# Attention of a hybrid decoder: the scan norm's wait, the prompt heads' softmax factors, and slot 0's scan part in the output projection

## The chip, the cores and the metric

The kernel runs on one core of one Trainium2 chip. The metric is the device time in microseconds (us) of one execution. Engines are TensorE (PE), VectorE (DVE), ScalarE (ACT), GpSimd (POOL) and SyncE (SP); each works through its own list of instructions in order, and they wait for each other on named semaphores.

## The reference, cut to what matters

The program is one inference step of a two-layer decoder for a prompt of 256 tokens and eight samples of four tokens each (32 rows), 288 token columns in all, with shared weights. The model width is 2048. Half of the mixer (1024 columns) is a state-space scan with a gated output, the other half is attention with eight query heads of 128 columns, two key/value heads and three branches: compressed blocks, selected blocks and a sliding window. Each half has its own norm, and one output projection takes both:

```python
def dense_gqa(q, k, v, dist, valid):
    s = jnp.einsum('...tkgd,...skd->...kgts', q, k).astype(jnp.float32) * HEAD_DIM ** -0.5
    s = s - alibi_slopes()[:, :, None, None] * dist[..., None, None, :, :]
    p = masked_softmax(s, valid[..., None, None, :, :])
    o = jnp.einsum('...kgts,...skd->...tkgd', p.astype(v.dtype), v)
    return o, p
...
def mix_output(ssm_y, gates, o_cmp, o_slc, o_win, p):
    bsz, t_len = ssm_y.shape[:2]
    attn = gates[..., 0:1] * o_cmp + gates[..., 1:2] * o_slc + gates[..., 2:3] * o_win
    attn = attn.reshape(bsz, t_len, ATTN_WIDTH).astype(ssm_y.dtype)
    h = jnp.concatenate([rmsnorm(ssm_y, p['norm_ssm_out']), rmsnorm(attn, p['norm_attn_out'])], axis=-1)
    return h @ p['w_out']
```

The softmax divides by its row sum, so a probability's factor is its branch's gate over that sum. After the mixer comes a gated feed-forward part (`swiglu_ffn`) of width 5632. Everything is float32.

## The kernel before, in words

Both layers run the same code, the second 1637 us after the first. The lines below are those of the profile.

**The heads' loop (PE L1113 to L1142).** The eight prompt heads go in pairs, a and b_. For a head, `scores` (L1075) multiplies queries with the keys of the three branches; on DVE `prompt_bias` (L1965) adds the distance term and finds the row maxima; on ACT `prompt_exp` (L1491) takes the exponentials and their sums; on DVE `prompt_scale` (L1969) turns sums and gates into six factors by four short dependent steps and multiplies the three tiles of probabilities p1 (2x256 columns), p0 (2x128) and pc (2x15); PE transposes them (`turn_p`, L1087), ACT copies the transposes out of the banks (`turned`, L1499), and PE forms the weighted sums (`weigh`, L1098), which DVE copies out (`prompt_out`). Between these steps PE multiplies the samples' queries with key groups (`half_group`, `keys`, L1047), whose banks DVE empties (`keys_out`, L1906). The loop runs three times over i (L1139), with the scores of the next pair ahead of the transposes of this one. Before it PE sums the squares of the scan's output (`z_sum`) into bank 3, which `weigh` writes later, and it waits ahead of the loop for DVE's variance (`sn_var`, L1138). Heads 6 and 7 have their scores in the loop; their transposes and sums come later.

**The samples' value loop (PE L1188 to L1230).** For each sample b, 0 to 7, PE multiplies the transposed probabilities with 16 blocks of pages and with four of window rows (the fifth chunk, n == 4). SP and POOL load the pages and SP the window rows (`window_values`, L599) in the fixed order of L609 to L628, each load after the buffer that it fills is free (`vring_free`). Into the loop are put: transposes of heads 6 and 7 after b = 1 and 2, their `weigh` after b = 3, the sums of the attention norm after b = 4 (L1219), and after b = 5 and 6 `early_half` (L1169), which multiplies the scan half of the first block of output columns of slot 1 in unsplit float32. The weights of slot 1 (row 1 of `w_out`, 2 MB) are loaded by SP after it has waited for all heads' sums (L620 to L622).

**The output projection (L1253 and on).** Eight rows of `w_out` go through two slots. A product is split into three fast ones (`half`, L1238): ACT rounds half a row (`high`, L1539) into WH, DVE takes the rest (`low_half`, L2090) into WL, and the input is split alike (`high_x`, L1550, and `low_x`, L2065; parts 0 and 1 are the scan's, 2 and 3 the attention's). One half is 48 matmuls. Slot 0 has both halves in split form, slot 1 in its first round only the attention half. The second half's low part, once done, frees the slot (`freed`) for the next row. Ahead of it stand the turned outputs of the samples (`turn_o`), the squares of the samples' attention (`as_sq`), their sum on PE (`as_stat`) and their norm on DVE.

## Time and profile before

| | us |
|---|---|
| median of three runs | 3293.6 (3292.68 to 3297.05) |
| profiled execution | 3289.5 |
| its span | 3288.0 |
| PE busy | 3143.3 (96%) |
| DVE busy | 1822.1 (55%) |
| ACT busy | 1203.5 (37%) |
| POOL busy | 351.0 (11%) |

The profiled execution is one more execution than the three; its span is what the records cover. The attention stretch of the first layer, from the heads' loop to the output projection, lies at about 530 to 691 us of the span, that of the second at 2167 to 2327. The busy share of PE is an average over the span: outside of these stretches PE is nearly always busy, and within them it is not. PEclk and clock mean the clock that TensorE was granted as a share of 2.4 GHz.

### The profile page before, as it was taken

What the parts mean: (1) busy time and instruction counts of PE and PEld (TensorE: products, weight loads), DVE (VectorE), ACT (ScalarE), POOL (GpSimd) and SP (SyncE); (2) the same over time, 40 slices, a digit from 0 to 9 for tenths busy, and PEclk for the clock granted to TensorE, in tenths of its full rate; (3) what the DMA queues carried; (4) which work ended last, traced back from release to release, by engine and by line L of the source; (5) the groups of instructions that cost most, each with busy time, mean ns of one, the idle gap of its engine ahead of it and who ended that gap; (6) DMA issues with size and microseconds to landing.
All of it is one profiled execution on the core that took longest, in us unless ns stands there. A gap on an engine that the chain in (4) does not pass through costs nothing. (4 is left out here: it accounts for less than half of the span.)

```text
span 3288.0 us, 56737 instructions
## 1 busy us (share of the span) xinstructions
PE 3143.3 (96%) x22022; PEld 2831.2 (86%) x22022; DVE 1822.1 (55%) x2446; ACT 1203.5 (37%) x1485; POOL 351.0 (11%) x698
## 2 busy tenths in 40 slices
PE   7999998799999999999999999987999999999998
PEld 5776776589999999999967777765899999999998
DVE  6886565645444444444468856566554444444454
ACT  3112553434333333333331135534333333333333
POOL 3002234500000000000030022344000000000000
PEclk9999999999999999999999999999999999999999
DMA  5346357844444444444244363678444444444443
GB/s 218 148 153 247 113 188 242 284 187 154 168 164 157 174 153 175 158 153 170 111 170 174 140 243 114 204 244 291 167 164 154 173 158 162 170 156 162 168 154 131
DMA packets 139791, 576.66 MB, mean 175 GB/s; under 512 B 22082, under 2 KB 87747, under 8 KB 114275
## 3 DMA queue, kind: packets, MB, share of 16 engines
q1 hardware_dynamic: 109890, 472.27, 39.5%
q0 software_dynamic: 28128, 81.40, 7.4%
q10 hardware_dynamic: 1600, 20.84, 1.6%
q8 instruction: 90, 1.47, 0.2%
q14 instruction: 83, 0.67, 0.1%
HBM read 566.89 MB, written 24.18 MB: 180 GB/s over the span
## 5 line engine op out<-in xcount | busy, mean ns | idle before, releaser
L1248 PE MATMUL banks<-normed_hi,weights_hi 128*128 128x288 f32 x4224 | 1250.9, 296 | 6.5 <-DVE ffn_hidden L1629 3.4
L1248 PE MATMUL banks<-normed_lo,weights_hi 128*128 128x288 f32 x4224 | 1246.1, 295 | 0.0
L1248 PE MATMUL banks<-normed_hi,weights_lo 128*128 128x288 f32 x4224 | 1241.9, 294 | 0.0
L1629 DVE TENSOR_TENSOR weights_lo<-weight_slots,weights_hi 128x2048 fp32r<-128x2048 f32 x294 | 673.7, 2291 | 955.6 <-ACTq L1548 950.3
L1545 ACT ACTIVATE weights_hi<-weight_slots 128x2048 fp32r<-128x2048 f32 x292 | 559.2, 1915 | 1052.7 <-PE banks L1248 1050.6
L1248 PEld LDWEIGHTS banks<-normed_hi,weights_hi 128*128 128x128 f32 x4224 | 791.5, 187 | 8.6 <-issue 4.8
L1248 PEld LDWEIGHTS banks<-normed_hi,weights_lo 128*128 128x128 f32 x4224 | 795.7, 188 | 0.0
L1248 PEld LDWEIGHTS banks<-normed_lo,weights_hi 128*128 128x128 f32 x4224 | 793.1, 188 | 0.0
L816 PE MATMUL banks<-normed,weight_slots 128*128 128x288 f32 x1664 | 415.4, 408 | 0.0
L816 PEld LDWEIGHTS banks<-normed,weight_slots 128*128 128x128 f32 x1664 | 312.4, 190 | 97.2 <-issue 14.6
L1015 PE MATMUL banks<-conv_high,conv_weights 128*128 128x508 f32 x1024 | 332.9, 406 | 17.0 <-DVE conv_low_b L1629 10.2
L449 DVE TENSOR_TENSOR arena<-arena 128x256 f32<-128x256 f32 (+9 forms) x560 | 268.6, 480 | 53.6 <-ACT arena L1305 9.3
L1015 PEld LDWEIGHTS banks<-conv_high,conv_weights 128*128 128x128 f32 x1024 | 193.2, 191 | 71.6 <-DVE conv_low_b L1629 17.0
L1469 ACT ACTIVATE conv_high<-arena 128x512 fp32r<-128x512 f32 x256 | 158.0, 628 | 173.8 <-PE banks L1015 173.6
L390 POOL DMA_DIRECT2D arena<-in_cache_cmp x256 | 137.6, 538 | 289.2 <-issue 248.2
L1248 PE MATMUL banks<-mixed_hi,weights_hi 128*128 128x288 f32 x480 | 144.4, 301 | 6.9 <-DVEq L2098 6.9
L1248 PE MATMUL banks<-mixed_lo,weights_hi 128*128 128x288 f32 x480 | 142.9, 298 | 0.0
L1248 PE MATMUL banks<-mixed_hi,weights_lo 128*128 128x288 f32 x480 | 142.5, 297 | 0.0
L1629 DVE TENSOR_TENSOR conv_low_a<-arena,conv_high 128x512 fp32r<-128x512 f32 x128 | 86.5, 690 | 73.4 <-ACT conv_high L1469 72.1
L1629 DVE TENSOR_TENSOR conv_low_b<-arena,conv_high 128x512 fp32r<-128x512 f32 x128 | 87.6, 691 | 69.1 <-ACT conv_high L1469 67.8
L1305 ACT ACTIVATE projected<-banks 128x576 f32<-128x576 f32 x26 | 16.9, 651 | 287.7 <-PE banks L816 287.7
L640 POOL DMA_DIRECT2D arena<-in_ssm_b x8 | 6.0, 750 | 1025.4 <-issue 1016.0
(346 smaller groups left out, 2933.8 us busy)
## 6 DMA issues: line engine op xcount, KB each, us to landing
weight_slots<-in_w_gu SPq DMA_DIRECT2D x88, 2048.0 KB, 8.2
weight_slots<-in_w_down SPq DMA_DIRECT2D x44, 2048.0 KB, 8.2
weight_slots<-in_w_in SPq DMA_DIRECT2D x26, 2048.0 KB, 9.5
arena<-in_cache_cmp SPq DMA_DIRECT2D x256, 128.0 KB, 4.4
arena<-in_cache_cmp POOLq DMA_DIRECT2D x256, 128.0 KB, 4.6
weight_slots<-in_w_out SPq DMA_DIRECT2D x16, 2048.0 KB, 8.4
out_win_kept<-in_win_rows ACTq DMA_DIRECT2D x32, 508.0 KB, 8.1
weight_slots<-in_w_glu SPq DMA_DIRECT2D x8, 1024.0 KB, 6.7
```

The lines of the kernel that those rows point to most:

```text
L390: eng.dma_start(AR[:, o:o + 256], T["cache_cmp"][bass.ds((lay * 160 + page) * 2 + k, 1)] .rearrange("a p x -> p (a x)")).then_inc(S[f"raw{ ...
L449: return eng.tensor_tensor(out, a, b, op)
L640: pool.dma_start(BNQ[q % 2].rearrange("p r j x -> p r (j x)"), row("ssm_b", lay).rearrange("p (r y) -> p r y", r=2)[:, :, 256 * q:256 * q ...
L816: mm = pe.matmul(PS[s][:, m, 0:TOK], WR[:, s, c, 128 * m:128 * m + 128], hc(c), start=c == 0, stop=c == KC - 1)
L1015: mm = pe.matmul(acc, w, x, start=i == hf == 0 and x is hi and w is wh, stop=i == 15 and hf == 1 and x is lo)
L1248: mm = pe.matmul(out, wt[:, buf, col], x[:, rhs + c, :], start=begin and c == 0 and i == 0, stop=(hf == 1 if end is None else end) and c = ...
L1305: act.activation(dst, src, ACT.Copy).then_inc(S[sem], by)
L1469: act.activation(HRG[:, n % 4, :].rearrange("p (g x) -> p g x", x=16), RAW[u % 2][:, :, i, :], ACT.Copy)\
L1545: w = act.activation(WH[:, hf ^ flip, :], WR[:, s, 8 * hf:8 * hf + 8, :].rearrange("p a b -> p (a b)"), ACT.Copy)
L1629: return dve.tensor_tensor(out, a, b, op)
```

## The change

First, the wait for `sn_var` moves from ahead of the heads' loop to the first `weigh`. `prompt_scale` becomes two: `prompt_factor` on DVE waits for both heads of a pair, makes the factors of both in one chain and multiplies p1 alone; `prompt_scale` on ACT multiplies p0 and pc by activations with a scale per row, and it is what signals `p_ready`. The semaphore `sw_max` becomes `row_stats`, which counts DVE's factor steps too.

Second, `weigh` of heads 6 and 7 moves from after b = 3 to after b = 2, the two early halves from after b = 5 and 6 to after b = 4 and 5. The load of row 1 into slot 1 moves from SP to ACT, behind the `turned` of heads 6 and 7, with the same waits.

Third, the scan half of slot 0's first block is multiplied unsplit by `first_half`: four matmuls ahead of the sum of the samples' squares, twelve behind it. Only attention halves of the first rows of the two slots are split, each into its own buffer, so the swaps of the buffers (`flip`) go, and the count of split units before the feed-forward part falls from 15 to 14. On DVE the order becomes: low part of slot 0's weights, the samples' norm, low parts of the attention's input, low part of slot 1's weights, release of slot 1, release of slot 0 once `first_half` is through, low parts of the scan's input.

```diff
-                sp.wait_ge(S["po_done"], NQ)
-                sp.wait_ge(used[1], J_OUT // 2)
-                sp.dma_start(slot(1), row("w_out", lay * 8 + 1)).then_inc(full[1], 16)
...
+                    if n == 0:
+                        pe.wait_ge(S["sn_var"], 1)
...
-                pe.wait_ge(S["sn_var"], 1)
...
-                    if b == 3:
                         weigh(6, a, 1)
                         weigh(7, b_, 1)
                     if b == 4:
...
                             pe.wait_ge(S["an_sq"], c + 1)
                             pe.matmul(bank(5)[:, 0:SEQ], ones, SQ[:, c % 2, 0:SEQ], start=c == 0, stop=c == SC - 1)\
                                 .then_inc(S["an_stat"], 1)
+                        early_half(0)
                     if b == 3:
                         pe.drain().then_inc(S["o_done"], 1)
                     if b == 5:
-                        early_half(0)
+                        early_half(1)
                         turn_o(0)
-                    if b == 6:
-                        early_half(1)
                 pe.drain().then_inc(S["o_done"], 1)
                 turn_o(4)
 
+                def first_half(m, cs):
+
+                    for c in cs:
+                        mm = pe.matmul(PS[0][:, m, 0:TOK], WR[:, 0, c, P * m:P * m + P], HC[:, c, :], start=c == 0, stop=False,
+                                       skip_group_check=True)
+                    return mm
+
+                pe.wait_ge(S["o_kept"], 2)
+                pe.wait_ge(full[0], 16 * (J_OUT // 2 + 1))
+                first_half(0, range(4))
                 pe.wait_ge(S["as_sq"], 1)
                 pe.matmul(bank(5)[:, SEQ:TOK], ones, SQ[:, 1, 0:SMP], start=True, stop=True).then_inc(S["as_stat"], 1)
+                first_half(0, range(4, SC))
+                first_half(1, range(SC)).then_inc(S["as_stat"], 1)
...
-                out_slot(0, 0, flip=0)
-                pe.wait_ge(S["x_lo"], 4)
-                half(2, 0, 0, [PS[1][:, m, 0:TOK] for m in range(2)], 8, 8, False, hi=MH, lo=ML, end=True)
+                pe.wait_ge(S["x_lo"], 2)
+                for s in range(2):
+                    half(s, 0, s, [PS[s][:, m, 0:TOK] for m in range(2)], 8, 8, False, hi=MH, lo=ML, end=True)
...
+                def prompt_scale(n, h):
+
+                    act.wait_ge(S["row_stats"], (2, 3, 4, 6)[n // 2])
+                    for c, v in ((2, h.p0[:, 0]), (3, h.p0[:, 1]), (4, h.pc[:, 0]), (5, h.pc[:, 1])):
+                        act.activation(v, v, ACT.Copy, scale=h.d[:, c:c + 1])
+                    act.drain().then_inc(S["p_ready"], 1)
...
+                    for j, h in enumerate(HEADS):
+                        prompt_scale(2 * i + j, h)
                     for j, h in enumerate(HEADS):
                         turned(2 * i + j, h)
...
+                    prompt_scale(6 + j, h)
+                for j, h in enumerate(HEADS):
                     turned(6 + j, h)
+                act.wait_ge(S["po_done"], NQ)
+                act.wait_ge(used[1], J_OUT // 2)
+                act.dma_start(WR[:, 1, :, :].rearrange("p a b -> p (a b)"),
+                              T["w_out"][bass.ds(lay * 8 + 1, 1)].rearrange("a p x -> p (a x)")).then_inc(full[1], 16)
...
-                for n in range(2):
-                    high_x(n, "sn_normed", 4 * n + 4)
-                high(0, F_OUT, 0, flip=0)
+                for s in range(2):
+                    act.wait_ge(full[s], F_OUT)
+                    act.activation(WH[:, s, :], WR[:, s, 8:16, :].rearrange("p a b -> p (a b)"), ACT.Copy)
+                    act.drain().then_inc(S["wh_ready"], 1)
                 norm_root(act, "as", 1, NV[:, 0, SEQ:TOK], NR[:, 0, SEQ:TOK])
                 for n in range(2, 4):
                     high_x(n, "as_normed", 4 * n - 4)
+                for n in range(2):
+                    high_x(n, "sn_normed", 4 * n + 4)
...
-                def prompt_scale(n, h):
-                    dve.wait_ge(S["p_exp"], n + 1)
-                    f = h.d
+                def prompt_factor(n):
+
+                    dve.wait_ge(S["p_exp"], n + 2)
+                    f = SM[:, 0:32].rearrange("p (j x) -> p j x", j=2)[:, :, 8:14]
+                    gates_ = GR[:, 0:2, 3 * n:3 * n + 6].rearrange("p t (j c) -> p t j c", j=2)
                     dve.tensor_scalar(f, f, TINY, None, ALU.max)
                     dve.drain()
                     dve.reciprocal(f, f)
                     dve.drain()
-                    tt(f[:, 0:2], f[:, 0:2], GR[:, 1, bass.ds(3 * n + 1, 2)], ALU.mult)
-                    tt(f[:, 2:4], f[:, 2:4], GR[:, 0, bass.ds(3 * n + 1, 2)], ALU.mult)
-                    tt(f[:, 4:6], f[:, 4:6], GR[:, 0:2, bass.ds(3 * n, 1)].rearrange("p t a -> p (t a)"), ALU.mult)
+                    tt(f[:, :, 0:2], f[:, :, 0:2], gates_[:, 1, :, 1:3], ALU.mult)
+                    tt(f[:, :, 2:4], f[:, :, 2:4], gates_[:, 0, :, 1:3], ALU.mult)
+                    for t in range(2):
+                        tt(f[:, :, 4 + t], f[:, :, 4 + t], gates_[:, t, :, 0], ALU.mult)
                     dve.drain()
-                    for c, (v, w) in enumerate(((h.p1, 256), (h.p0, 128), (h.pc, NCMP_P))):
-                        tt(v, v, f[:, 2 * c:2 * c + 2].unsqueeze(2).to_broadcast([P, 2, w]), ALU.mult)
-                    dve.drain().then_inc(S["p_ready"], 1)
+                    for h in HEADS:
+                        tt(h.p1, h.p1, h.d[:, 0:2].unsqueeze(2).to_broadcast([P, 2, 256]), ALU.mult)
+                    dve.drain().then_inc(S["row_stats"], 1)
...
-                    prompt_scale(2 * i, a)
-                    prompt_scale(2 * i + 1, b_)
+                    prompt_factor(2 * i)
...
-                low_x(0)
...
+                def low_only(s):
+
+                    dve.wait_ge(S["wh_ready"], s + 1)
+                    tt(WL[:, s, :], WR[:, s, 8:16, :].rearrange("p a b -> p (a b)"), WH[:, s, :].bitcast(F32), ALU.subtract)
+                    dve.drain().then_inc(S["wl_ready"], 1)
+
+                low_only(0)
                 norm_all(dve, "as", lambda c: HC[:, SC + c, SEQ:TOK], lambda c: HC[:, SC + c, SEQ:TOK], C_NATT, SC, stat=5,
                          sums=1, cols=slice(SEQ, TOK))
-                low_half(0, 0, 1, flip=0)
-                low_x(2)
-                low_x(3)
+                for n in range(2, 4):
+                    low_x(n)
+                low_only(1)
+                dve.drain().then_inc(freed[1], 1)
+                dve.wait_ge(S["as_stat"], 2)
+                dve.drain().then_inc(freed[0], 1)
+                for n in range(2):
+                    low_x(n)
```

## Rows read from the trace of the kernel before

**Rows 1.** Page part 4, chain that ended last: shares of the span by engine.
```profile
PE 39%; DVE 5%; DMA 1%; DVEq 1%; issue 1%; SPq 1%; ACT 1%; PEld 0%; ACTq 0%; PEldq 0%
```

**Rows 2.** PE in order of time, second layer's heads' loop: start, us, operation, idle before.
```profile
2205.10 1.93 PE L1055 MATMUL banks<-projected,arena 128*32 128x256 f32 x16 [6.64 <-DVE squares_var L731]
...
2211.93 0.31 PE L1091 MATMUL banks<-consts,weight_slots 128*128 128x128 f32 x1
...
2212.93 1.07 PE L1055 MATMUL banks<-arena 128*32 128x256 f32 x16
...
2228.16 1.62 PE L1055 MATMUL banks<-projected,arena 128*32 128x256 f32 x16 [1.80 <-DVEq L1913]
```

**Rows 3.** DVE in order of time, second layer.
```profile
2204.58 0.46 DVE L731 TENSOR_SCALAR squares_var<-banks 128x288 f32<-128x288 f32 x1
...
2215.99 1.14 DVE L1951 SCALAR_TENSOR_TENSOR weight_slots<-consts,banks 128x512 f32<-128x512 f32 x2 [0.16 <-PE banks L1095]
...
2222.77 0.24 DVE L1972 TENSOR_SCALAR smalls<-smalls 128x6 f32<-128x6 f32 x1
...
2223.73 1.13 DVE L1629 TENSOR_TENSOR weight_slots<-weight_slots,smalls 128x512 f32<-128x512 f32 x3
...
2232.86 1.14 DVE L1951 SCALAR_TENSOR_TENSOR weight_slots<-consts,banks 128x512 f32<-128x512 f32 x2 [1.91 <-PE banks L1095]
...
2330.40 2.28 DVE L1629 TENSOR_TENSOR weights_lo<-weight_slots,weights_hi 128x2048 fp32r<-128x2048 f32 x1
```

**Rows 4.** DVE in order of time, first layer.
```profile
567.50 0.46 DVE L731 TENSOR_SCALAR squares_var<-banks 128x288 f32<-128x288 f32 x1
...
579.88 1.14 DVE L1951 SCALAR_TENSOR_TENSOR weight_slots<-consts,banks 128x512 f32<-128x512 f32 x2 [0.16 <-PE banks L1095]
...
595.11 1.14 DVE L1951 SCALAR_TENSOR_TENSOR weight_slots<-consts,banks 128x512 f32<-128x512 f32 x2 [0.21 <-PE banks L1095]
```

**Rows 5.** Windows: us; busy of PE, PEld, DVE, ACT, POOL; PEclk, DMA share, GB/s.
```profile
2285.00:2290.00 5.00, 2.27 (x25) 1.70 (x26) 0.00 (x0) 0.00 (x0) 3.61 (x7) 1.00 1.07 359
...
2325.00:2330.00 5.00, 2.18 (x9) 2.21 (x10) 4.33 (x12) 1.22 (x3) 0.00 (x0) 0.50 0.00 0
```

**Rows 6.** PE in order of time, value loop of both layers.
```profile
2275.41 0.33 PE L1091 MATMUL banks<-consts,weight_slots 128*128 128x128 f32 x1
...
2287.72 0.65 PE L1193 MATMUL banks<-arena 128*32 128x128 f32 x16 [2.87 <-DMA arena<-in_win_v]
...
651.52 1.07 PE L1193 MATMUL banks<-arena 128*32 128x128 f32 x16 [4.92 <-DMA arena<-in_win_v]
```

**Rows 7.** The chain in order of time, value loop: start, us, what.
```profile
2285.79 10.55 DMA arena<-in_win_v
```

**Rows 8.** PE in order of time, output projection (two records per float32 matmul).
```profile
2304.64 4.15 PE L1176 MATMUL banks<-normed,weight_slots 128*128 128x288 f32 x16
...
2327.82 0.58 PE L1248 MATMUL banks<-mixed_hi,weights_hi 128*128 128x288 f32 x1 [3.16 <-DVEq L2098]
...
2348.83 0.40 PE L1248 MATMUL banks<-mixed_hi,weights_hi 128*128 128x288 f32 x1 [0.20 <-DVEq L2098]
```

**Rows 9.** ACT in order of time, second layer.
```profile
2200.43 0.39 ACT L1494 ACTIVATE weight_slots<-weight_slots,smalls 128x128 f32<-128x128 f32 x1
...
2205.16 0.29 ACT L1494 ACTIVATE weight_slots<-weight_slots,smalls 128x15 f32<-128x15 f32 x1
...
2274.32 1.28 ACT L727 ACT_TABLE_LOAD   x1
```

**Rows 10.** SP's DMA issues in order of time, second layer.
```profile
2292.81 0.33 SPq L622 DMA_DIRECT2D weight_slots<-in_w_out  x1
```

**Rows 11.** DMA issues of two windows: KB each, median us from issue to landing.
```profile
weight_slots<-in_w_out SPq DMA_DIRECT2D x1, 2048.0 KB, 8.7
...
weight_slots<-in_cmp_w ACTq DMA_DIRECT2D x2, 1024.0 KB, 7.9
```

**Rows 12.** Page part 5: ACT's rounding of half a row, mean of all.
```profile
L1545 ACT ACTIVATE weights_hi<-weight_slots 128x2048 fp32r<-128x2048 f32 x292 | 559.2, 1915 | 1052.7 <-PE banks L1248 1050.6
```

More of the change, by code:

```diff
@@ L1251, in half, with out_slot @@
                     mm.then_inc(S["split_used"], 1)
-                def out_slot(s, i, flip=1):
+                def out_slot(s, i):
                     pe.wait_ge(S["out_evac"], 2 * i + s + 1)
                     for hf in range(2):
-                        pe.wait_ge(S["x_lo"], 2 * hf + 2)
-                        half(4 * i + 2 * s - flip, hf, hf ^ flip, [PS[s][:, m, 0:TOK] for m in range(2)], 8, 8 * hf, hf == 0,
+                        pe.wait_ge(S["x_lo"], 4)
+                        half(4 * i + 2 * s - 2, hf, hf, [PS[s][:, m, 0:TOK] for m in range(2)], 8, 8 * hf, hf == 0,
                              hi=MH, lo=ML)
@@ L1282, in gate_up @@
                                 pe.wait_ge(S["fn_normed"], 4 * hf + 4)
-                                half(U_GU + 8 * i + 4 * m + 2 * s, hf, 1 - hf, [PS[2 * m + s][:, t, 0:TOK] for t in range(2)], 8, 8 * hf, hf == 0)
+                                half(U_GU + 8 * i + 4 * m + 2 * s, hf, hf, [PS[2 * m + s][:, t, 0:TOK] for t in range(2)], 8, 8 * hf, hf == 0)
                                 if first and m == s == hf == 0:
@@ L1294, in down @@
                         for hf in range(2):
-                            half(U_DN + 2 * DR * r + 2 * j, hf, 1 - hf, [bank(m)[:, 0:TOK] for m in range(8)], 2, 2 * hf, begin and hf == 0,
+                            half(U_DN + 2 * DR * r + 2 * j, hf, hf, [bank(m)[:, 0:TOK] for m in range(8)], 2, 2 * hf, begin and hf == 0,
                                  (lambda m: pe.wait_ge(S["down_evac"], 4 * r + m // 2 + 1)) if begin and hf == 0 else None)
@@ L1538, in _, with high @@
                 norm_root(act, "an", 1, NV[:, 0, 0:SEQ], NR[:, 0, 0:SEQ])
-                def high(s, full_, u, hidden_=None, halves=range(2), flip=1):
+                def high(s, full_, u, hidden_=None, halves=range(2)):
                     for hf in halves:
@@ L1572, in fn_square @@
                     w.then_inc(S["x_hi"], 1)
-                act.wait_ge(full[1], F_OUT)
-                act.wait_ge(S["split_used"], 3)
-                act.activation(WH[:, 0, :], WR[:, 1, 8:16, :].rearrange("p a b -> p (a b)"), ACT.Copy)
-                act.drain().then_inc(S["wh_ready"], 1)
                 fn_square(0)
@@ L1580, in _ @@
                     for s in range(2):
-                        high(s, F_OUT + 16 + 16 * i, 4 * i + 3 + 2 * s)
+                        high(s, F_OUT + 16 + 16 * i, 4 * i + 2 + 2 * s)
                         fn_square(2 * i + s + 1)
@@ L2053, in _ @@
                     prompt_max(h)
-                for j, h in enumerate(HEADS):
-                    prompt_scale(6 + j, h)
+                prompt_factor(6)
                 norm_recip(dve, "sn", 1, NV[:, 0, :], NR[:, 0, :], NV[:, 1, :])
@@ L2113, in out_add @@
                 def out_add(j, s):
[L2114 removed]
+                    dve.wait_ge(S["split_used"], 2 * j + 2 if j else 3)
                     v = XT[:, bass.ds(2 * j, 2), :]
@@ L2133, in _ @@
                 for j in range(7):
-                    if j == 0:
-                        dve.wait_ge(S["wh_ready"], 3)
-                        tt(WL[:, 0, :], WR[:, 1, 8:16, :].rearrange("p a b -> p (a b)"), WH[:, 0, :].bitcast(F32), ALU.subtract)
-                        dve.drain().then_inc(S["wl_ready"], 1)
-                        dve.drain().then_inc(freed[1], 1)
-                    elif j < 6:
-                        low((j + 1) % 2, 2 * j + 1)
-                    else:
-                        low(1, 13)
+                    if j:
+                        low((j + 1) % 2, 2 * j)
                     out_add(j, j % 2)
```

24 lines of the change are left out of this document (10 added, 14 removed).

## The prediction

> **What bounds the kernel now.** I read the page's chain that ended last first [rows 1]: TensorE (PE) carries 39 points of the half that is listed, and most of that is the output and feed-forward matmuls, which the change leaves alone. So the change can only pay in the attention stretch of each of the two layers, some 160 us, where PE waits for others. In order of time, three things set the end there.
>
> First the heads' loop (prompt heads in pairs). PE stands 6.64 us for the scan norm's variance and 1.80 us in the second pair [rows 2]; VectorE (DVE) is nearly gapless. From one pair's second bias step to the next pair's it takes 2232.86 - 2215.99 = 16.87 us [rows 3], in the first layer 595.11 - 579.88 = 15.23 us [rows 4].
>
> Then the samples' value loop (eight samples, b = 0 to 7). The transfers are full there, 359 GB/s at a share of 1.07 [rows 5], and PE waits for window rows: 2.87 us for b = 3 in the second layer, 4.92 us in the first [rows 6]. The chain runs through the window load of b = 4, issued at 2285.79 and landed 10.55 us later [rows 7].
>
> Last the step into the output projection: PE starts at 2327.82 after 3.16 us of idle, and the second load into slot 0 (row 2) starts to be multiplied at 2348.83 [rows 8]. Before that the stretch 2325 to 2330 runs at a granted clock of 0.50, that is 1.2 GHz [rows 5].
>
> **Part 1: the wait, the joint factors, the scaling on ScalarE (ACT).** The moved wait lets one key group and two score steps run some 5 us earlier, but the first transposes need both heads' probabilities, so what counts is when these are ready. Removed on DVE: two scalings per pair, each 2223.73 + 1.13 - 2222.77 = 2.09 us and 0.1 of drain, 4.3 together [rows 3]. Added: one chain of short steps, 0.96 us as before (2222.77 to 2223.73) plus about 0.1 for a fourth product and 0.1 of signal, then two products of 512 columns; three of 512, 256 and 30 take 1.13 [rows 3], so two are 1.45 by columns. Together 2.5 with the drain, and DVE gains 1.8 per pair. On ACT come four copies with a scale per head: an exp of 128 columns is 0.39 us [rows 9], four at most 1.6; two have 15 columns and starts overlap, so I take 1.1 with the drain, 2.2 a pair. They stand ahead of the evacuation of the transposes on ACT, which needs the transposes anyway; nothing else queues behind them.
>
> First pair: the second head's last exp starts at 2205.16 [rows 9] and ends with its sum some 0.5 later; plus 2.5 and 2.2 the transposes start at 2210.3, now 2211.93 [rows 2]. Warm, the second bias step starts 1.7 earlier; the first layer's one stands 579.88 - 567.50 = 12.38 us behind the scan variance against 2215.99 - 2204.58 = 11.41 in the second [rows 3, 4], so 2.7 there. But PE now idles about 3 us before the transposes. If the clock falls as it did after the 6.64 us (16 products of a key group take 1.93 there and 1.07 later [rows 2], so 1.7 more for a group of 32, and 0.3 for transposes), 2.0 of that is gone.
>
> Second pair: 6.8 us from the bias step to the factors (now 2222.77 - 2215.99 [rows 3]), 2.5, the first head's 1.1, transposes 1.0 (2211.93 to 2212.93 [rows 2]), key group 1.9, transposes 1.0, signals 0.2: 14.5 against 15.2 and 16.9, so 0.7 and 2.4.
>
> Third pair: 1.8 of DVE, less 0.4 of waiting for a key group and 0.5 for the last weighted sum (both estimates from the second pair's order): 0.9.
>
> Sum warm: 4.3 in the first layer, 5.0 in the second. I take off 1.5 for the clock, nearer to its price than to nothing because the idle exceeds the 1.80 us after which the next group was slow too (1.62 for 16 products [rows 2]): **2.8 and 3.5**, with ends 2.3 and 5.0.
>
> **Part 2: the value loop.** The gain arrives here whole only if the transfers follow. At the start they do: the loop's own loads are issued from sample 0's end on, so earlier by about as much.
>
> Heads 6 and 7: the factors now wait for both exps, done when ACT loads its next table at 2274.32 [rows 9], and 2.5 + 1.1 later is 2277.9, where PE transposes at 2275.41 now [rows 6]: a new wait of 2.5 us. The weighted sums of both heads go ahead of sample 3, into the time that PE now waits. By PE alone the loop would take the idle of 4.92 and 2.87 [rows 6] less these 2.5, so 2.4 and 0.4, 1.4 in the mean beyond the start's gain. By the load of b = 4 it is the start's gain, plus or minus what happens to that load.
>
> SP no longer waits for the weighted sums before the row for slot 1 (issue at 2292.81 [rows 10]); the 2 MB row is issued by ACT right after them, some 5 us earlier against sample 4's load, on another queue. ACT waits there with only the attention norm's squares behind it, which need the same sums. The price of the collision: none if the load of b = 4 has landed, and 2.1 MB at 0.36 MB/us [rows 5] = 5.8 us if all of the row goes first. A 1 MB load issued by ScalarE earlier in the layer took 7.9 us [rows 11], about half of a full stream's rate. Against it stands that GpSimd's pages for sample 7, which wait for sample 3, come about 4 us later against this load (the time of the weighted sums, an estimate) and leave it the room. I let the two cancel: **0**, ends +2.4 and -5.8. The early half needs the row some 14 us after its issue, which 7.9 us for half the size just allows.
>
> Here the Trainium skill speaks against the change. Its page "DMA: Bandwidth & Descriptors", section "Issuing engines are not separate DMA queues", says that transfers from ScalarE, SyncE and GpSimd end on the same 16 engines and interleave, and that a second issuer saves only issue time. By that rule the earlier row takes its turns out of the window load, and the result is that of the third case below; the 7.9 us agree that a load on ACT's queue gets a share and no more.
>
> **Part 3: the scan part of slot 0 unsplit.** Added: 16 float32 matmuls of 288 columns, at an early half's 4.15 us for eight [rows 8] 8 us, half of them ahead of the samples' norm's end, in PE's idle time. Removed: one split half of 48 matmuls. Three halves, 144 matmuls, lie between 2327.82 and 2348.83 [rows 8], 21.0 us with about 1.5 for the slow clock: 0.135 us each, 6.5 a half. Also removed are the high and low parts of the scan output that PE waited for.
>
> The new order, by estimate from the steps of before: the loop ends at 2319.8; turned outputs 2321.7, four matmuls and the norm's sum 2324.0, the rest 2329.9. DVE: squares summed 2323.5, one low part of the weights (2.28 [rows 3]), norm 2.7, and then, behind ACT's rounding, two low parts of the attention input: 2331.9. PE then multiplies two halves in 13.0 us: 2344.9, 3.9 earlier than 2348.83.
>
> But row 2 can't be there. Slot 0 is released after the second low part of the weights, 2331.9 + 2.28 and signals = 2334.5, while it was 2330.40 + 2.28 and signals. The load takes 8.7 [rows 11], rounding on ACT 1.9 [rows 12], the low part on DVE 2.3, signals 0.1: 2347.5. PE waits 2.6 for it. So **1.3 us** a layer; the ends are 0 (the load takes a window load's 10.55) and 3.9 (it doesn't bind). The wait also covers a slow clock after the 2 us idle at 2330.
>
> **Sum.** 2.8 + 3.5 + 0 + 2 x 1.3 = 9.0 us with rounding. The profiled execution took 3289.5 us (span 3288.0, 1.5 around it), 4.1 below the median of the three; the difference is taken off the median: 3293.6 - 9.0 = **3284.6 us**.
>
> **The rivals.** A: the loop is PE's, the load of b = 4 lands in time, and the heads' loop stays warm: 4.65 + 1.4 + 1.3 a layer, 14.7 us, **3278.9**. For it: the relief from GpSimd's pages; against it: 10.55 us for a window load of some 0.5 MB in a full stream.
>
> B: the clock takes the heads' loop's gain in both pairs: the lower end 2.3 less 0.8 for slow transposes in the second, plus 1.3 a layer, 5.6 us, **3288.0**. For it: a slow group after each idle stretch like the new one [rows 2]; against it: in the first layer the two pairs' distance is 1.6 us shorter at the same work.
>
> C, the other side: in the value loop the row on ACT's queue goes ahead of the load of b = 4. Place: the last window chunk of sample 4. It costs up to 5.8 us and, since PE then idles some 6 us, another 1.2 for a cold clock in the norm's sums. It turns the sum negative once it exceeds 3.15 + 1.3 = 4.45 us a layer; at 7.0 each layer loses 2.55, **3298.7**; more where the first pair is cold too.
>
> D: it does not do what it says, the stretch stays bound by loads alone: slot 1's row and sample 4's load end the loop when they do now, 2 x 1.3, **3291.0**.
>
> **How the numbers follow.** Forecast (3280.5 to 3288.5) 0.45, A 0.15, B 0.13, C 0.15, D 0.12. A measurement of this kernel tells 0.2%, 6.6 us, from no change; the line is at 3287.0. Faster: 0.37 of the forecast, all of A, 0.05 of B: 0.57. Slower (over 3300.2): 0.07 of C. Counting C's cold variant and the spread of the three runs (3292.7 to 3297.1) I give 0.11 to slower and 0.32 to the same. The range goes from A, less the spread of runs, 3276, to just short of C, 3297.
>
> **What would show it.** Right: transposes of the first pair at 5.8 us behind the scan variance; 14 to 15 us between the second bias steps of two pairs; about 2.5 us of idle before head 6's transposes; the window load of b = 4 still about 10 us after its issue; PE waiting 2 to 3 us for row 2 with a slot 0 load issued 2 us after PE began the split half. Wrong: if that wait is missing, part 3 is worth 3.9; if sample 4 waits over 4 us for its window, C decides; if the first key group behind the first transposes takes 1.9 us for 16 products, B.

## The result and the profile after

The changed kernel takes 3273.2 us (median of four runs, 3267.8 to 3273.6) against 3293.1 (four runs, 3290.6 to 3297.1): the ratio is 0.994, with an interval of 0.9926 to 0.9954. That is 20 us less, about twice the forecast of 9.0 and below its range. The profiled executions differ by 15.9 us (3273.6, span 3272.1; before 3289.5, span 3288.0).

I split each layer's attention into three stretches, read from PE's rows: *heads*, the heads' loop (from the key group with 0.61 us of idle ahead of it to sample 0's first product), *loop*, the samples' value loop (from there to the second group of turned outputs), and *step*, the step into the output projection (from there to the first product of row 2). Before: 72.6, 54.3, 28.6 us in the first layer and 72.9, 52.7, 28.2 in the second. After: 70.6, 50.8, 25.9 and 70.6, 50.1, 26.2. The gain lies in all three, and the largest part is in the one where the forecast had nothing.

The chain that ended last, by engine (answers to [rows 1]); SP's queue falls from 1% to 0%:
```profile
PE 39%; DVE 5%; DVEq 1%; DMA 1%; issue 1%; ACT 1%; ACTq 1%; PEld 0%; SPq 0%; PEldq 0%
```
PE in order of time, second layer, from the heads' loop to the output projection (answers to [rows 2, 6, 8]). Each line has the start, the length in us, the operation, and in brackets the idle before it and what ended it:
```profile
2185.89 1.07 PE L1052 MATMUL banks<-weight_slots,arena 128*32 128x256 f32 x16 [0.61 <-DVEq L1935]
...
2191.21 1.07 PE L1052 MATMUL banks<-projected,arena 128*32 128x256 f32 x16 [1.89 <-DVEq L1935]
...
2201.19 0.47 PE L1088 MATMUL banks<-consts,weight_slots 128*128 128x128 f32 x1 [4.42 <-ACTq L1519]
...
2203.08 1.94 PE L1052 MATMUL banks<-arena 128*32 128x256 f32 x16
...
2206.17 0.33 PE L1088 MATMUL banks<-consts,weight_slots 128*128 128x128 f32 x1
...
2266.38 0.33 PE L1088 MATMUL banks<-consts,weight_slots 128*128 128x128 f32 x1 [3.23 <-ACTq L1519]
...
2306.57 1.08 PE L1181 MATMUL banks<-consts,arena 128*128 128x32 f32 x8 [0.89 <-DVEq L2097]
2307.49 2.19 PE L1235 MATMUL banks<-normed,weight_slots 128*128 128x288 f32 x8
...
2309.70 6.07 PE L1235 MATMUL banks<-normed,weight_slots 128*128 128x288 f32 x24
2317.88 0.40 PE L1256 MATMUL banks<-mixed_hi,weights_hi 128*128 128x288 f32 x1 [2.11 <-DVE mixed_lo L1651]
...
2332.73 0.40 PE L1256 MATMUL banks<-mixed_hi,weights_hi 128*128 128x288 f32 x1 [0.27 <-DVEq L2118]
```
The 6.64 us for the variance are gone and 4.42 for ACT's scaled probabilities have come. Behind them the key group takes 1.94 us for its first 16 products, and the granted clock (PEclk, here the number ahead of the last two) is 0.54:
```profile
2201.00:2206.00 5.00, 4.81 (x40) 2.72 (x40) 2.57 (x7) 1.22 (x4) 3.97 (x8) 0.54 1.07 349
```
In the value loop the one wait of size is the new one, 3.23 us ahead of head 6's transposes at 2266.38 (3.44 in the first layer); none for a window row is left. DVE in the heads' loop (answers to [rows 3]):
```profile
2195.46 0.46 DVE L728 TENSOR_SCALAR squares_var<-banks 128x288 f32<-128x288 f32 x1
...
2207.37 1.14 DVE L1973 SCALAR_TENSOR_TENSOR weight_slots<-consts,banks 128x512 f32<-128x512 f32 x2 [1.38 <-PE banks L1092]
...
2221.83 1.14 DVE L1973 SCALAR_TENSOR_TENSOR weight_slots<-consts,banks 128x512 f32<-128x512 f32 x2 [0.15 <-PE banks L1092]
```
From the variance to the second bias step it is 11.91 us (11.41 before), from there to the next pair's 14.46 (16.87 before; in the first layer 14.46 against 15.23). The issues, SP's and then ACT's (answers to [rows 10]):
```profile
2272.06 8.58 SPq L605 DMA_DIRECT2D arena<-in_win_v  x2
```
```profile
2277.27 0.34 ACTq L1554 DMA_DIRECT2D weight_slots<-in_w_out  x1
```
Sample 4's window is the first of the two at 2272.06; row 1 leaves ACT 5.2 us behind it. The window lands after 9.0 us, the row after 10.2.

### The profile page after: what moved, and what is told of

Read it like the earlier page. It is cut to its first block and busy times, and to the rows that moved or that the text cites. A ratio compares the mean times of both kernels' runs of the same rounds, so it can differ in the third digit from the quotient of the medians.

```text
span 3272.1 us, 56643 instructions
## 1 busy us (share of the span) xinstructions
PE 3141.4 (96%) x21990; PEld 2827.9 (86%) x21990; DVE 1805.9 (55%) x2380; ACT 1217.1 (37%) x1547; POOL 350.9 (11%) x698
## 5 line engine op out<-in xcount | busy, mean ns | idle before, releaser
L1568 ACT ACTIVATE weights_hi<-weight_slots 128x2048 fp32r<-128x2048 f32 x288 | 551.5, 1915 | 1053.3 <-PE banks L1256 1050.5
L813 PEld LDWEIGHTS banks<-normed,weight_slots 128*128 128x128 f32 x1664 | 312.4, 190 | 97.2 <-issue 14.6
L1012 PE MATMUL banks<-conv_high,conv_weights 128*128 128x508 f32 x1024 | 331.4, 405 | 15.5 <-DVE conv_low_b L1651 10.2
L1012 PEld LDWEIGHTS banks<-conv_high,conv_weights 128*128 128x128 f32 x1024 | 192.2, 190 | 69.9 <-DVE conv_low_b L1651 17.0
L1256 PE MATMUL banks<-mixed_hi,weights_hi 128*128 128x288 f32 x448 | 134.1, 299 | 6.4 <-DVE mixed_lo L1651 4.2
L1256 PE MATMUL banks<-mixed_lo,weights_hi 128*128 128x288 f32 x448 | 132.8, 296 | 0.0
L1256 PE MATMUL banks<-mixed_hi,weights_lo 128*128 128x288 f32 x448 | 132.5, 296 | 0.0
```

The lines of the kernel that those rows point to most:

```text
L813: mm = pe.matmul(PS[s][:, m, 0:TOK], WR[:, s, c, 128 * m:128 * m + 128], hc(c), start=c == 0, stop=c == KC - 1)
L1012: mm = pe.matmul(acc, w, x, start=i == hf == 0 and x is hi and w is wh, stop=i == 15 and hf == 1 and x is lo)
L1256: mm = pe.matmul(out, wt[:, buf, col], x[:, rhs + c, :], start=begin and c == 0 and i == 0, stop=(hf == 1 if end is None else end) and c = ...
L1568: w = act.activation(WH[:, hf, :], WR[:, s, 8 * hf:8 * hf + 8, :].rearrange("p a b -> p (a b)"), ACT.Copy)
```

## The experiments

Each kernel was run beside the kernel before, whose median was 3289.7 us beside e1 to e4, 3291.9 beside e5 to e8, 3290.4 beside e9 to e12 and 3292.5 beside e13 to e16. Lengths are first layer / second layer in us, from one trace each; times are medians. "The window" of a sample is the load of its window rows.

| run | heads | loop | step | time |
|---|---|---|---|---|
| before, second trace (e13) | 72.9 / 72.5 | 54.1 / 55.7 | 28.8 / 29.4 | 3294.3 (one run) |
| changed (e1) | 70.2 / 70.1 | 50.1 / 52.6 | 26.1 / 26.2 | 3272.2 |
| part 1 undone (e2) | 72.6 / 72.7 | 58.5 / 58.9 | 25.7 / 25.8 | 3293.9 |
| part 2 undone (e3) | 70.1 / 70.0 | 51.9 / 52.4 | 25.8 / 26.2 | 3274.1 |
| part 3 undone (e4) | 70.5 / 70.1 | 50.8 / 51.5 | 28.5 / 29.6 | 3277.3 |
| row 1 on SP (e5) | 69.8 / 70.7 | 51.7 / 50.5 | 26.1 / 26.2 | 3273.4 |
| part 1 undone, row 1 on SP (e6) | 72.7 / 72.5 | 50.7 / 51.0 | 26.2 / 25.7 | 3278.0 |
| transposes inside (e7) | 70.5 / 70.1 | 58.3 / 58.6 | 26.1 / 25.8 | 3287.0 |
| the same, row 1 on SP (e8) | 70.6 / 70.0 | 50.1 / 50.0 | 26.2 / 25.7 | 3273.1 |
| before, pages held (e9) | 72.4 / 72.7 | 56.7 / 57.1 | 29.0 / 28.9 | 3295.2 |
| e8, slot 0 released earlier, pages held (e10) | 70.5 / 70.7 | 48.4 / 48.9 | 24.6 / 24.6 | 3267.9 |
| part 1 alone (e11) | 70.1 / 70.1 | 51.5 / 51.3 | 29.6 / 28.3 | 3279.0 |
| variance wait back (e12) | 71.1 / 71.5 | 51.5 / 51.5 | 26.2 / 26.1 | 3274.8 |
| changed, pages held (e14) | 70.1 / 70.1 | 50.1 / 50.4 | 25.9 / 26.2 | 3274.7 |
| e10 without the hold (e15) | 70.1 / 70.1 | 50.6 / 51.2 | 24.7 / 24.6 | 3268.8 |
| slot 0 released earlier (e16) | 70.7 / 69.9 | 50.1 / 51.7 | 26.2 / 26.2 | 3272.9 |

**The change once more** (no edit).

> The change once more, in more rounds. In the two profiled executions the changed kernel is 15.9 us shorter (spans 3288.0 and 3272.1), in the medians of the single runs 20.0 us. Theory 'a low draw': the profiled execution of before lies by chance some 4 us low, the true difference is that of the medians, 18 to 21 us, and the trace of before misses some of its usual waiting. Theory 'a high sample': the few runs of before were by chance high, and the difference is 15 to 17 us.

3272.2 against 3289.7, ratio 0.9941 (0.9928 to 0.9955): 17.6 us, between the ranges of the two theories. In the second layer PE waited for sample 4's window, which took 12.2 us, and that loop is the longest of the changed kernel's four:
```profile
2281.13 0.65 PE L1191 MATMUL banks<-arena 128*32 128x128 f32 x16 [2.28 <-DMA arena<-in_win_v]
```
Runs of before spread from 3279 to 3302 in the whole study.

**Part 1 undone.** The factors are made per head on DVE again and the wait goes back:
```diff
-                    if n == 0:
-                        pe.wait_ge(S["sn_var"], 1)
+                pe.wait_ge(S["sn_var"], 1)
...
-                    prompt_factor(2 * i)
+                    prompt_scale(2 * i, a)
+                    prompt_scale(2 * i + 1, b_)
```


> The changed kernel with part 1 alone undone (the scan norm's wait ahead of the heads' loop, factors per head and all three products on VectorE). In the traces the value loop starts 2.1 and 2.3 us earlier after the change, but TensorE then waits 3.4 and 3.2 us for the transposes of head 6, which did not wait before. Theory 'the value loop is TensorE's': undoing part 1 loses 4.4 and gives back up to 6.6, so the kernel is 0 to 3 us faster than the changed one. Theory 'the window loads set the loop's end': the wait is given back to the loads, and the kernel is about 4 us slower than the changed one. Trace: start of b = 0 some 2 us later than in the changed kernel, no wait ahead of head 6's transposes; the first theory has no waits of over 1 us for window rows, the second has 2 to 5 us at b = 3 or 4.

Neither theory: 3293.9, slower than before (1.0011, 1.0001 to 1.0021) and 22 us slower than the changed kernel. The wait for head 6 is gone as expected, but PE waits 9.39 and 10.61 us for sample 4's window. PE, the issues of SP and of ACT, and the landing times, second layer:
```profile
2300.63 1.08 PE L1190 MATMUL banks<-arena 128*32 128x128 f32 x16 [10.61 <-DMA arena<-in_win_v]
```
```profile
2284.40 0.34 ACTq L1542 DMA_DIRECT2D weight_slots<-in_w_out  x1
```
```profile
weight_slots<-in_w_out ACTq DMA_DIRECT2D x1, 2048.0 KB, 12.4
arena<-in_win_v SPq DMA_DIRECT2D x1, 512.0 KB, 15.9
```
Without the new wait the weighted sums come earlier, and row 1 leaves ACT 0.3 us ahead of the window's load (2284.68); in the first layer it leaves 2.5 us behind it, and the window takes 17.5 us.

**Part 2 undone.**
```diff
-                act.dma_start(WR[:, 1, :, :].rearrange("p a b -> p (a b)"),
+                sp.dma_start(slot(1), row("w_out", lay * 8 + 1)).then_inc(full[1], 16)
...
+                    if b == 3:
                         weigh(6, a, 1)
```


> The changed kernel with part 2 alone undone (weighted sums of heads 6 and 7 after b = 3, early halves after b = 5 and 6, row 1 loaded by SyncE after the weighted sums). In the traces the value loop gained 3.5 and 2.6 us beyond its earlier start. Theory 'part 2 made that': 6 us slower than the changed kernel or more, since the new wait of 3.3 us for head 6's transposes stays and the wait for the window rows of b = 3 comes back. Theory 'the earlier start brought the loads earlier': within 2 us of the changed kernel.

2 us slower, not clear of the noise: the second theory. The new wait for head 6 (3.55 and 3.24 us) stays, and the wait for sample 3's window does not come back beyond 0.7.

**Part 3 undone.**
```diff
-                first_half(0, range(4))
...
-                for s in range(2):
-                    half(s, 0, s, [PS[s][:, m, 0:TOK] for m in range(2)], 8, 8, False, hi=MH, lo=ML, end=True)
+                out_slot(0, 0, flip=0)
```


> The changed kernel with part 3 alone undone (slot 0's scan part split again). From the loop's end to the first product of row 2 the changed kernel needs 25.9 and 26.2 us, before 28.6 and 28.2. Theory 'part 3 gave 2.7 and 2.1': 4.8 us slower than the changed kernel. Theory of the prediction, that row 2 takes most of it back: 2.7 us slower. Theory 'the rest of the projection also gains': in the first layer another 0.75 us came behind row 2, so 5.5 us.

5.1 us slower, with the step 2.4 and 3.5 us longer than in e1. The prediction's 2.7 falls; between 4.8 and 5.5 the runs can't tell.

**Row 1 on SP, the rest as changed; then the same with part 1 undone.**
```diff
-                act.dma_start(WR[:, 1, :, :].rearrange("p a b -> p (a b)"),
+                sp.wait_ge(S["po_done"], NQ)
+                sp.wait_ge(used[1], J_OUT // 2)
+                sp.dma_start(slot(1), row("w_out", lay * 8 + 1)).then_inc(full[1], 16)
```


> The changed kernel, but row 1 is loaded by SyncE again, in its old place behind sample 4's window load and behind the wait for the weighted sums (these stay after b = 2). In the changed kernel row 1 leaves ScalarE 4.4 and 5.1 us behind sample 4's window load, so it is already behind it. Theory 'the new wait for head 6's transposes keeps the row behind the window load': the same as the changed kernel within 2 us, loop (sample 0's first product to the last turned outputs) 50 to 52.5 us. Theory 'the other queue gives the gain': 3 us slower or more, and the windows of samples 5 to 7 late.

> Part 1 undone as before, and row 1 back on SyncE; the weighted sums stay after b = 2 and part 3 stays. With part 1 undone the loop took 58.5 and 58.9 us, with 9.4 and 10.6 us of waiting for sample 4's window, and row 1 left ScalarE 2.5 us behind and 0.3 us ahead of that window's load, which landed 17.5 and 15.9 us later. Theory 'the collision of row 1 with that load makes the wait': without it the loop is 52 to 54 us and the kernel 9 to 13 us faster than with part 1 undone, some 3282 to 3285. Theory 'the earlier weighted sums make TensorE arrive early, and it waits for the same loads anyway': the waits stay and the kernel is within 3 us of 3294.

With part 1 the queue makes no difference (3273.4). Without it the queue alone makes 15.9 us (3278.0 against 3293.9), and the loop falls from 58.5 and 58.9 to 50.7 and 51.0. The collision is shown: the two kernels differ only in who issues row 1 (and, with it, in sample 5's window now standing behind the row in SP's list). In this kernel the loop is as short as in the changed one although no wait for head 6 stands in it: the weighted sums stand ahead of sample 3, and the wait for its window, 2.9 to 4.9 us in before, is gone. SP's issues in that kernel, and their landing:
```profile
2275.67 0.64 SPq L605 DMA_DIRECT2D arena<-in_win_v  x1
...
2277.70 0.33 SPq L622 DMA_DIRECT2D weight_slots<-in_w_out  x1
```
```profile
weight_slots<-in_w_out SPq DMA_DIRECT2D x1, 2048.0 KB, 14.0
arena<-in_win_v SPq DMA_DIRECT2D x1, 512.0 KB, 10.0
```
Here the row follows the window by 2.0 us, closer than the 2.5 that were too close on ACT's queue, and the window lands after 10.0 instead of 17.5. In the first layer it is 0.6 us and 7.9.

**Head 6's transposes inside sample 2, with row 1 on ACT and on SP.**
```diff
-                    if b == 1:
-                        turn_p(6, a)
...
                         mm.then_inc(S["vring_free"], 1)
+                        if b == 2 and n == 2:
+                            turn_p(6, a)
```


> The changed kernel with the transposes of head 6 moved from behind sample 1 into sample 2, behind its third block of pages; row 1 stays on ScalarE. TensorE's wait of 3.2 to 3.9 us for these transposes should fall to about 1. Theory 'the loop is TensorE's': 2 to 3 us a layer less, 4 to 6 in all, some 3267. Theory 'collision': the weighted sums end 2 to 3 us earlier, row 1 comes closer to sample 4's window load (4.4 to 5.1 us behind it now), the load lands after 13 us or more and TensorE waits for it: the gain is lost or it is slower, 3272 to 3280.

> The same with row 1 on SyncE behind sample 4's window load. Theory 'the loop is TensorE's': as the run before, 4 to 6 us less than the changed kernel. Theory 'collision': faster than the run before by the window wait that this saves, and 0 to 5 us faster than the changed kernel. If the window loads end late all the same, they bind by themselves: the same as the changed kernel.

The wait for head 6 falls to 1.3 to 1.7 us, the row leaves ACT 0.5 us behind the window's load in the second layer, the load takes 15.6, and PE waits:
```profile
2300.76 1.08 PE L1191 MATMUL banks<-arena 128*32 128x128 f32 x16 [9.58 <-DMA arena<-in_win_v]
```
14.8 us slower than the changed kernel (3287.0). With the row on SP that is gone (3273.1), but so is the gain. The wait for head 6 is 1.0 and 1.1 us there, and PE waits 1.8 us for sample 4's window and 0.8 for row 1 instead:
```profile
2278.02 0.64 PE L1194 MATMUL banks<-arena 128*32 128x128 f32 x16 [1.77 <-DMA arena<-in_win_v]
```
The loop is not PE's alone.

**The pages of sample 7 held, in the kernel before and in the changed one.**
```diff
                 for b in range(4, NB):
+                    if b == 7:
+                        pool.wait_ge(S["vwin0_full"], 48)
                     values(pool, b, "more")
```


> The kernel before with one added wait: GpSimd issues its eight pages of sample 7 (1 MB) only when sample 4's window has landed. Before, these pages leave 0.7 and 1.5 us ahead of that window's load, which then takes 11.4 and 10.5 us; in the changed kernel they leave 7.0 us behind it and it takes 9.0 to 12.2. Theory 'the value loop gained because these pages no longer go ahead of the window': the load takes 8 to 9 us, the loop 51 to 52 us instead of 54.3 and 52.7, the kernel 2 to 5 us faster. Theory 'the window load is late because it is issued late' (17.9 us after the loop's start, 15.6 in the changed kernel): the wait for the window stays within 1 us and so does the kernel.

> The changed kernel with the pages of sample 7 held until sample 4's window has landed. In the changed kernel they leave 7.0 us behind that window's load. Theory 'the pages no longer matter there': within 2 us of the changed kernel (3272 to 3273). Theory 'holding moves the load to sample 5's window and the pages, as in the kernel before': 3 to 5 us slower.

Both of e9's theories fall: 4.9 us slower than before. Sample 4's window does land after 10.2 and 8.4 us, but sample 5's is late (1.63 and 0.63 us), and the weighted sums behind waits of 3.9 and 3.8 us take 7.6 and 8.2 us. In the changed kernel the hold does nothing that can be told.

**Before, a second trace** (no edit).

> The kernel before once more, for a second trace. Theory 'the value loop of before is spread by its waits and by the clock behind them': loop between 52 and 57 us, with 5 to 8 us of waits for window rows and weighted sums of heads 6 and 7 that take 4.4 us where the clock stays at 2.4 GHz and up to 7.6 where it is at 1.2. Theory 'the first trace was typical': 54.3 and 52.7 again within half a us.

The first theory. The weighted sums of heads 6 and 7, from their first product to the next sample's, take 4.2 us in every kernel that has them after b = 2, and 4.4 after b = 3 where no long wait is ahead of them (e3, e11). In the two traces of before they take 5.6, 4.4, 6.0 and 8.2. PE and the clock in the worst:
```profile
2286.55 1.08 PE L1193 MATMUL banks<-arena 128*32 128x128 f32 x16 [3.16 <-DMA arena<-in_win_v]
2287.56 1.22 PE L1104 MATMUL banks<-weight_slots,v_rows 128*128 128x256 f32 x2
```
```profile
2288.00:2293.00 5.00, 5.00 (x14) 3.34 (x14) 0.00 (x0) 0.00 (x0) 2.15 (x4) 0.50 1.07 364
2293.00:2298.00 5.00, 4.89 (x44) 2.68 (x46) 0.69 (x1) 0.72 (x2) 0.00 (x0) 0.50 0.59 174
```
A wait of 3.16 us, and then 1.2 GHz through all the sums. In the changed kernel the same product takes 0.60 at 2272.85.

**Part 1 alone (e11), and the changed kernel with the wait put back (e12, whose edit this is).**
```diff
-                    if n == 0:
-                        pe.wait_ge(S["sn_var"], 1)
...
+                pe.wait_ge(S["sn_var"], 1)
```


> The kernel before with part 1 alone. Theory 'the heads' loop gives 2.4 and 2.7 us and the value loop the rest': value loop 52 us in both layers (as with part 2 undone), so 2.4 + 2.7 + 2.4 + 0.5 = 8 us faster than before. Theory 'only the heads' loop gains, the wait for head 6's transposes eats the rest': 5 us faster. The prediction's sum for this part was 6.3.

> The changed kernel with the wait for the scan norm's variance put back ahead of the heads' loop; the factors in one chain and the scaling on ScalarE stay. Theory 'the moved wait gives the first pair its start': the first transposes are then held by a key group and two score steps behind the variance, some 7.3 us behind it instead of 5.7, and the kernel is 2 to 3 us slower than the changed one. Theory 'the clock takes it': the long idle stretch then lies ahead of the key group instead of ahead of the transposes and costs the same, so it is the same within 1 us.

Part 1 alone is 11.3 us faster (0.9965, 0.9952 to 0.9978), more than either theory: heads 2.6 us a layer, loop 2.8 us (mean 51.4 against 54.2 in the two traces of before). Putting the wait back costs 2.7 us in the medians, where the two intervals overlap, and about 1 us a layer in the heads' loop of the traces: the first theory is nearer, but the times alone don't show it.

**Slot 0 released earlier; and the best kernel, with and without the hold.**
```diff
+                dve.wait_ge(S["as_stat"], 2)
+                dve.drain().then_inc(freed[0], 1)
                 low_only(1)
                 dve.drain().then_inc(freed[1], 1)
-                dve.wait_ge(S["as_stat"], 2)
-                dve.drain().then_inc(freed[0], 1)
```


> The changed kernel with slot 0 released ahead of the low part of slot 1's weights, nothing else. Row 2 then leaves 2.6 us earlier. The prediction had TensorE wait 2.6 us for row 2; the traces show 0.3 to 1.5, of which 0.2 to 0.3 stand in the kernel before too. Theory 'row 2's load sets it': 1 to 2.5 us faster than the changed kernel. Theory 'ScalarE's squares and VectorE's order set it': within 1 us of the changed kernel.

> Four edits to the changed kernel: head 6's transposes inside sample 2, row 1 on SyncE, slot 0 released ahead of the low part of slot 1's weights, and the pages of sample 7 held as in the run before. Without the last two, TensorE waits 1.8 us for sample 4's window, 0.8 for row 1 and up to 1.4 for row 2. Theory 'the order of the loads': these three waits shrink to nearly nothing, 2 to 4 us a layer, so 3264 to 3270. Theory 'the loads as a whole bind at 50 us': the loop stays at 50 us and only row 2's wait goes, 1 to 2 us in all, 3271 to 3273.

> The changed kernel with head 6's transposes inside sample 2, row 1 on SyncE and slot 0 released earlier, the pages of sample 7 not held. With the hold it took 3267.9. Theory 'the hold gives the loop 1.4 us a layer' (50.1 and 50.0 against 48.4 and 48.9): 3270 to 3272. Theory 'the early release gave it all': 3268.

Alone the release gives nothing (3272.9). ACT in that kernel, as row 2's load (issued 2318.38) lands after 7.9 us, at 2326.3:
```profile
2327.22 0.69 ACT L1595 ACTIVATE norm_rstd<-residual 128x576 f32<-128x576 f32 x1 [8.63 <-DVE residual L1651]
2327.81 0.95 ACT L1597 ACTIVATE normed_hi<-residual,params 128x288 fp32r<-128x288 f32 x2
2328.66 1.90 ACT L1568 ACTIVATE weights_hi<-weight_slots 128x2048 fp32r<-128x2048 f32 x1
```
The row is there and waits for ACT's squares of the first finished block, which stand ahead of its rounding. These follow PE's first split half, which began at the slow clock in this trace (0.70 from 2318 to 2322); there the row's lateness is covered. In e10 and e15 the halves ran at the full clock in both layers (1.00), for a reason that no run shows, and the step is 24.6 us, 1.5 less than with the slow clock and 1.1 to 1.4 less than with the full clock and the wait for row 2. These two are the fastest kernels of the study: 3267.9 (0.9934, 0.9918 to 0.9951, against before) and 3268.8 (0.9931, 0.9918 to 0.9944), some 4 us below the changed one, near what can be told. The trace with the hold has a loop 2.2 us a layer shorter, the medians differ by 0.9; whether the hold gives anything there stays open.

## Why the prediction was wrong

**The sum.** With two traces of each kernel the means per layer are 72.7 to 70.4 (heads), 54.2 to 50.9 (loop), 28.8 to 26.1 (step): 2.35 + 3.3 + 2.7 = 8.4, two layers 16.8 us, against 17.6 and 20.0 measured. What is left lies outside of the three stretches. From row 2 of the first layer to the second layer's key group the traces have 1478 to 1484 us; the thirteen with part 3 have 2 us less in the mean than the five without, inside that spread, so whether part 3 also gains behind row 2 stays open.

**Term 1, heads' loop: 6.3 forecast, 4.7 measured.** The steps held: first transposes 5.8 us behind the variance forecast, 5.73 found; 14.5 us from pair to pair forecast, 14.46 found twice. Too small was what I took off for the clock. The 4.42 us of idle ahead of the transposes left the next key group at a slow clock, and the second bias step came 0.5 us earlier in the first layer and 0.5 later in the second, where a warm clock was to give 2.7 and 1.7. That is 2.2 us short in each layer, and the slow clock nearly accounts for it: in the second layer the transposes took 1.9 us for 1.0 (2201.19 to 2203.08) and the key group 3.1 for 1.9 (to 2206.17). The full price, 2.0, was in the text; I took 1.5 of it. Rival B's sign, 1.9 us for the 16 products, was found (1.94), but only in the first pair: in the second pair the groups took 1.07 and the distance held, so B's sum was wrong.

**Term 2, value loop: 0 forecast, 6.7 measured.** This is the step that failed: the path that was taken to set the loop's end. PE's own gain stood in the text, 1.4 us a layer, but I took the load of b = 4 to end the loop [rows 7], dropped that gain, and let a collision and a relief of this load cancel to 0. In the traces of before PE waits for this load 0.99 us once in four stretches, and in the profiled run of the changed kernel not at all. The idle that I counted for PE was incomplete too; in the first trace of before these were left out:
```profile
642.35 0.65 PE L1193 MATMUL banks<-arena 128*32 128x128 f32 x16 [2.07 <-DMA arena<-in_win_v]
...
2280.18 0.52 PE L1193 MATMUL banks<-weight_slots,arena 128*32 128x128 f32 x10 [1.33 <-issue]
...
2296.38 0.65 PE L1193 MATMUL banks<-arena 128*32 128x128 f32 x16 [0.99 <-DMA arena<-in_win_v]
```
For the second of them the profile shows no releaser. The clock behind a wait had no term in this part's sum: in the two traces of before it adds 0 to 3.8 us to the weighted sums (4.4 to 8.2 against the 4.4 of e3 and e11).

What the runs showed in its place: the loop is PE's work and its waits, and the new wait for head 6 stands in for the old ones. It was priced at 2.5 us and 3.2 to 3.9 were found. PE's other time in the loop is some 46 to 47 us, a part of it at the slow clock (50.1 less 3.9 in e1's first layer, 50.8 less 3.4 in the profiled run's); before, 4.0 to 7.0 us of such waits and the slow clock in the sums stood on top. In the changed kernel the loads of samples 3 and 4 run during the new wait, and when PE needs them they are there, but for the 2.28 us in e1. "By PE alone" with all of the idle, 6.99 less 3.44 and 5.19 less 3.23, gives 3.6 and 2.0 where 3.5 and 2.6 were found in the first trace. Most of it comes with part 1: with part 2 undone or never made the loop is 2 to 3 us shorter than before (e3, e11), and part 2 adds no more than 2 us within the change (e3). Part 2's earlier sums can give the same without part 1 (e6: 50.7 and 51.0); the two don't add up. That is rival A's mechanism, with a limit by the loads close to it: where the wait for head 6 is cut, they take over at the same length (e8: 50.1 and 50.0). A's sum, 14.7 us, is near the traces only by luck, because its errors cancel: heads 4.65 for 2.35, loop 1.4 for 3.3, step 1.3 for 2.7.

**Rival C was right as a mechanism and wrong on its condition.** Row 1 on ACT's queue does hold up sample 4's window, at 7.9 us a layer (58.5 and 58.9 against 50.7 and 51.0) where 7.0 was priced. But the decision is a distance in time: issued 0.3 us ahead of the window's load to 2.5 behind it, the row collides with it (e2, e7: the window takes 15.6 to 17.5 us); 4.4 to 5.2 behind, the window takes 9.0 to 12.2 in the changed kernel (first trace and e1), about the 8.0 to 12.1 that it takes in before (two traces) and e3 with the row 7 us or more behind it. Between 2.5 and 4.4 us on ACT's queue no run lies. The new wait for head 6 moves the weighted sums, and with them the row, into the safe place. I had put the row "5 us earlier against sample 4's load" and never worked out how far behind it that leaves it. It left it 5.2 us behind; in the second layer, 7.0 less 5 would have been 2.0. The 1 MB load in 7.9 us that I called about half of a full stream's rate is 0.13 MB/us, a little over a third of 0.36. So part 1 is worth 11 us alone and 22 within the change, and the parts can't be summed.

The Trainium skill's page "DMA: Bandwidth & Descriptors", section "Issuing engines are not separate DMA queues", says that transfers of all issuers interleave on the same 16 engines and that a second issuer saves only issue time. The traces agree that they share: in e2's second layer the row took 12.4 us and the window 15.9, in the kernel before 8.5 and 10.5. On what a second issuer saves it differs: with the same bytes, and the row issued within 2.5 us of the window in both kernels, the queue moved the window's landing from 15.9 and 17.5 us to 10.0 and 7.9 (e2, e6). So here the queue that the row was in decided which of the two landed first.

**Term 3, step: 2.6 forecast, 5.4 measured.** PE's start was right (11.3 us behind the turned outputs, forecast and found), and so was the release (2.6 us behind it). Too long was the wait for row 2, 2.6 us: 0.3 to 1.5 were found, since the load took 7.4 to 7.6 us and not 8.7, and since where the first halves began at 1.2 GHz they took 14.6 us instead of 13.0 and covered it (granted clock 0.57 from 2318 to 2322 in the second layer, 1.00 in the first layer's halves, which waited 1.51). Without that wait the 3.9 us of the upper end were still not reached, because of the same clock; e10 and e15, with the full clock and an earlier release, reach 4.1 a layer (28.8 to 24.6).

**The range** ended 3 us above the result: it went down to A and the spread of three runs, and A had the loop and the step too small, by more than its heads' loop was too large.

## What to carry to other kernels

A wait that an engine takes early can pay for the waits behind it: before pricing a new wait, list all idle time that follows in the stretch, with the slow clock behind each wait, and take off what the new wait covers. A load moved to another queue has to be placed against the loads that the consumer needs next: work out by how many us it leaves behind them, and move it only where it stays clearly behind, or keep it in their queue. And when a change has parts, undo each in the whole, not only alone: here one part undone cost 22 us, more than the whole change gives.

## What the runs showed of the hardware

A 2 MB load on ACT's queue, issued 2.5 us after a 0.5 MB load that stood on SP's queue behind eight pages, landed ahead of it (13.0 against 17.5 us after issue, e2). On SP's own queue, 0.6 and 2.0 us behind it, the small load landed first (7.9 and 10.0 against 13.4 and 14.0, e6). Right behind waits of 3.2 to 4.9 us the weighted sums, the same ten float32 products each time, took 5.6 to 8.2 us (before, e13, e9); behind one of 2.9 us they took 4.4, as in the same place with no long wait (e3, e11). The granted clock was 0.50 in the worst stretch (e13).
